# A weight stream in transfers of two neighbouring chunks: rows of 16 KB, three buffers of 2 MB in place of six of 1 MB

### What is the reference?

```python
def first_block(...):
    for l in range(2):
        # modulation, norm, projections; an RWKV-7 branch and a latent-attention branch, merged
        x = x + gate * (merged @ w_o[l])
        # a dense SwiGLU (l = 0), then a mixture of 8 experts, top 2, D_FF_EXPERT = 3584 (l = 1)
        x = x + gate * f
    return rmsnorm(x, norm_final)

def moe_swiglu(h, router_w, router_b, w1, w3, w2):
    logits = (h @ router_w).astype(jnp.float32) + router_b.astype(jnp.float32)
    top_v, top_i = lax.top_k(logits, TOP_K)
    ...
    for e in range(N_EXPERTS):
        out = out + combine[..., e:e + 1].astype(h.dtype) * swiglu(h, w1[e], w3[e], w2[e])
    return out

def second_block(...):
    # a mixer of three branches (Hyena, HGRN2, Fourier), then a mixture of 16 experts of width 512
    x = x + mod_x[5] * ff_x.reshape(B, L, D)
    return rmsnorm_2(x, final_norm_g)
```

### What does the change do?

Two neighbouring chunks lie side by side in DRAM, so that a partition's row is 16 KB, and SyncE copies both with one transfer. One semaphore serves both buffers, and the refill waits until both chunks are used. The place of each chunk in SBUF and the order of the stream are the same. The path for experts with too many tokens reads single chunks out of the new layout.

```diff
-    return out
+    return out.reshape(-1, 2, 128, CHUNK_COLS).transpose(0, 2, 1, 3).reshape(-1, 128, 2 * CHUNK_COLS)
...
-        chunk_in = [signal(f"chunk_in{n}") for n in range(RING)]
+        both_in = [signal(f"chunks_in{n}") for n in range(RING // 2)]
+        chunk_in = [both_in[n // 2] for n in range(RING)]
...
+        ring_flat = ring[:, :, :].rearrange("p r n -> p (r n)")
+
         @block.sync
         def _(sp):
-            for n in range(RING):
-                sp.dma_start(ring[:, n, :], stream_in[n]).then_inc(chunk_in[n].handle, 16)
+            half = RING // 2
+            for m in range(half):
+                sp.dma_start(ring_flat[:, 2 * m * CHUNK_COLS:(2 * m + 2) * CHUNK_COLS], stream_in[m])\
+                    .then_inc(both_in[m].handle, 16)
             with sp.Fori(1, STREAM_CH // RING) as again:
-                for n in range(RING):
-
-                    sp.wait_ge(used.handle, (again - 1) * RING + n + 1)
-                    src = stream_in[bass.ds(again * RING + n, 1), :, :].rearrange("a p n -> (a p) n")
-                    sp.dma_start(ring[:, n, :], src).then_inc(chunk_in[n].handle, 16)
+                for m in range(half):
+
+                    sp.wait_ge(used.handle, (again - 1) * RING + 2 * m + 2)
+                    src = stream_in[bass.ds(again * half + m, 1), :, :].rearrange("a p n -> (a p) n")
+                    sp.dma_start(ring_flat[:, 2 * m * CHUNK_COLS:(2 * m + 2) * CHUNK_COLS], src)\
+                        .then_inc(both_in[m].handle, 16)
...
-    "stream": (STREAM_CH, 128, CHUNK_COLS), "x": (128, KD, S), "ctx": (128, KD, S), "pos": (128, S),
+    "stream": (STREAM_CH // 2, 128, 2 * CHUNK_COLS), "x": (128, KD, S), "ctx": (128, KD, S), "pos": (128, S),
```

More of the change, by code:

```diff
@@ L2017, in build @@
         splitT = flat(gT)[:, 512:768].rearrange("p (c s) -> p c s", c=2)
-        ring_flat = ring[:, :, :].rearrange("p r n -> p (r n)")
         def field(n, P):
@@ L2609, in source @@
             def source(e, j, p, n):
-                return e * (12 * P) + p * 12 + (stream_at + 2 * n + j)
+                return e * (6 * P) + p * 6 + (stream_at + 2 * n + j) // 2
             def by_half(chunk, pe, g, i):
@@ L2633, in _ @@
                                 for n in range(RING):
-                                    src = stream_in[bass.ds(source(e, j, p, n), 1), :, :]
+                                    at = (stream_at + j) % 2 * CHUNK_COLS
+                                    src = stream_in[bass.ds(source(e, j, p, n), 1), :, at:at + CHUNK_COLS]
                                     a.dma_start(fring[:, n, :], src.rearrange("a p n -> (a p) n"))\
```

### What did one profiled run look like?

How to read it: one execution, slowest core, us unless ns; L and a number is a source line. 1 busy time by engine, 2 the same in 40 slices (tenths; PEclk the granted TensorE clock), 3 DMA queues, 4 the chain that set the end, 5 groups by cost and what they waited for, 6 DMA issues and landing times.

```text
span 2696.2 us, 37708 instructions
## 1 busy us (share of the span) xinstructions
PE 2457.6 (91%) x15588; PEld 1521.9 (56%) x15589; DVE 565.0 (21%) x1162; ACT 444.3 (16%) x839; POOL 35.0 (1%) x28
## 2 busy tenths in 40 slices
PE   5999889999999889999999999999966987679896
PEld 3787768888787674444444444444444554553333
DVE  1234221001234232001000100100033137321112
ACT  1123101001223111101010101100112143120001
POOL 0001100000001000000000000000000000000000
PEclk7999899999999899999999999999988998889998
DMA  7335453443335447998999899899941125249994
GB/s 293 138 127 187 159 203 131 151 156 140 126 126 205 171 172 285 385 394 325 387 386 389 329 388 384 330 389 387 390 169 60 53 72 213 84 180 394 377 377 168
DMA packets 91282, 659.15 MB, mean 244 GB/s; under 512 B 10032, under 2 KB 11184, under 8 KB 11568
## 3 DMA queue, kind: packets, MB, share of 16 engines
q1 hardware_dynamic: 89280, 649.11, 61.9%
q10 hardware_dynamic: 1904, 8.56, 0.8%
HBM read 656.58 MB, written 1.05 MB: 244 GB/s over the span
## 4 chain that ended last, share of the span: by engine, by line
PE 84%; DVE 6%; DMA 6%; ACT 2%; issue 2%; SPq 0%; ACTq 0%; DVEq 0%
PE bank L425 81%; DMA ring<-stream_dram 4%; DMA hT<-pos_dram 1%; PE bank L2248 1%; DVE arena L3263 1%; DVE arena L668 1%; DVE arena L3207 1%; DMA hT<-ctx_dram 0%; PE bank L2254 0%; DVE xT L773 0%; PE bank L1027 0%; ACT L753 0%; ACT arena L750 0%; DVE hT L671 0%; PE bank L1586 0%
## 5 line engine op out<-in xcount | busy, mean ns | idle before, releaser
L425 PE MATMUL bank<-ring,arena 128*64 128x512 f32 (+2 forms) x5712 | 1057.8, 527 | 26.4 <-DMA ring<-stream_dram 24.7
L425 PEld LDWEIGHTS bank<-ring,arena 128*64 128x64 f32 (+1 forms) x5712 | 421.5, 137 | 644.9 <-issue 586.6
L425 PE MATMUL bank<-hT,ring 128*128 128x256 f32 (+1 forms) x2432 | 587.4, 402 | 23.9 <-ACT hT L683 14.3
L425 PEld LDWEIGHTS bank<-hT,ring 128*128 128x128 f32 x2432 | 468.0, 193 | 131.5 <-issue 70.9
L425 PE MATMUL bank<-arena 64*64 64x64 f32 (+7 forms) x4784 | 334.5, 260 | 45.2 <-DVE arena L3263 17.2
L425 PEld LDWEIGHTS bank<-arena 64*64 64x64 f32 (+4 forms) x4784 | 282.0, 158 | 124.2 <-issue 63.3
L425 PE MATMUL bank<-arena,ring 128*128 128x256 f32 (+3 forms) x944 | 206.3, 380 | 1.7 <-issue 1.7
L425 PEld LDWEIGHTS bank<-arena,ring 128*128 128x128 f32 (+3 forms) x944 | 171.5, 184 | 34.0 <-issue 4.6
L2295 DVE TENSOR_TENSOR arena<-arena,bank 128x512 f32<-128x512 f32 x28 | 19.3, 688 | 751.6 <-PE bank L425 751.6
L425 PE MATMUL bank<-arena,const 128*128 128x256 f32 (+2 forms) x256 | 73.2, 440 | 44.7 <-ACT arena L646 22.4
L2281 ACT ACT_TABLE_LOAD x28 | 35.9, 1283 | 451.2 <-PE bank L425 451.1
(11 more groups left out here) (356 smaller groups left out, 1155.5 us busy)
## 6 DMA issues: line engine op xcount, KB each, us to landing
ring<-stream_dram SPq DMA_DIRECT2D x618, 1024.0 KB, 6.9
arena<-late_dram ACTq DMA_DIRECT2D x1, 2432.0 KB, 10.5
const<-const_dram ACTq DMA_DIRECT2D x1, 1794.0 KB, 15.8
xT<-x_dram ACTq DMA_DIRECT2D x1, 1024.0 KB, 9.4
late<-late_dram ACTq DMA_DIRECT2D x1, 1024.0 KB, 5.0
hT<-ctx_dram ACTq DMA_DIRECT2D x1, 1024.0 KB, 12.9
out<-arena SPq DMA_DIRECT2D x2, 512.0 KB, 2.6
vec<-vec_dram ACTq DMA_DIRECT2D x1, 936.0 KB, 8.0
```

The source lines that it names most:

```text
L425: return nc.tensor.matmul(out, lhsT, rhs, start=start, stop=stop)
```

### What were the times without the change?

| | us |
|---|---|
| median of 3 runs | 2704.36 (2701.58 to 2707.54) |
| the profiled execution | 2697.94 |
| its span | 2696.2 |
| TensorE busy in the span | 2457.6 (91%) |
| VectorE, ScalarE busy | 565.0 (21%), 444.3 (16%) |
| queue of the stream, share of the 16 DMA engines | 61.9% |
| issue to landing of one chunk, median of 618 | 6.9 |

### Did it help?

Run time went up by 0.9%.

The changed kernel takes 2726.32 us (median of 4 runs, 2721.95 to 2732.2), the kernel before 2703.73 us on the same chip (2701.58 to 2707.54). The ratio is 1.009, 95% interval 1.0067 to 1.0112, so about 24 us were lost where 2 were forecast. The profiled execution took 2721.95 us. That of the kernel before took 2697.94 us, 6 us under its median, so places in the two traces lie up to 6 us further apart than the medians do.

The account below looks back on a forecast made before the run. The prediction took TensorE to bound the first mixture and the chain through the stream the second. Its terms, +1.6 - 1.2 + 0.3 + 1.5 = about +2 us, led from 2704.4 to 2706 us, range 2698 to 2714 us.

Parts of the forecast that it names:

- the start: Before the small loads: ScalarE's awaited third chunk lands one chunk (2.5 us) later, part comes back; +1.5 us.
- the stages that take single chunks: Stages ahead of the mixtures: DMA less than half busy, four chunks kept ahead; 0 to +0.5 us.
- The second mixture: Chain goes through the stream; coarser buffers cost +1.6 us over eight pairs of experts, longer rows return about 1.2 us.
- the refill that waits for the second chunk: Second mixture: buffers freed a matmul or so apart now refill together; about 0.2 us per pair, +1.6 us for eight.
- a faster rate: Second mixture: longer rows raise the rate 0 to 2%; up to -0.3 us per pair, about -1.2 us for eight.
- The first mixture: TensorE busy 139.89 of 140 us, stream keeps up at 387 GB/s; a different cut has nothing to give.

### Why was the prediction wrong?

The forecast was 2706 us, at most 2714, with about +2 us for the change; 2726.3 us were measured. Two terms that it had priced at +1.5 and +0 to 0.5 us, the start and the stages that take single chunks, cost most of it.

**The main cause: pairing starves the stages that take chunks one at a time.** The forecast read there that the DMA is less than half busy and that four chunks stay ahead, and gave 0 to +0.5 us. That step failed. The share is a mean; a burst decides. In the first layer TensorE uses up five chunks in 4.50 us and then needs the next; in the second, it needs five in a burst that took 5.1 us before. With pairs, a refill that could have gone out long before is held until its neighbour is used, and the chunk counts as landed only with its neighbour. In the first layer the chunk that is needed next was issued 11 us ahead of the burst before, and 1.3 us after the burst's begin in the changed kernel. Runs separate the two effects. Holding the refills back alone cost 0.13% (interval -0.01% to 0.27%), with no matmul waiting there. Counting the landing together alone cost 0.05% (-0.07% to 0.16%), with one wait of 1.5 us. Both together, still with 1 MB transfers and 8 KB rows, cost 0.48% (0.33% to 0.62%), or 13 us of the 24, with waits of 4.2 and 1.7 us; the changed kernel waits 4.6 and 1.7 us at the same places. Each half eats slack that the other needs. Of the 13 us, 2.5 are the later issue at the start. The two waits make 5, if the 0.9 us are taken off for which TensorE stood still at the first place anyway. What is left fits the lower clock (granted 0.53 in the 6 us behind the first wait, where the kernel before kept 1.00; from the burst to the next norm TensorE took 7.2 us longer than before, and only 3.3 of them are the longer standstill), but it was not summed up place by place, and a part of it may be no more than how two executions differ.

**The second cause is the start: the forecast was right about the wait, wrong about the loads behind it.** The forecast had ScalarE wait one chunk longer before it issues the small loads (2.5 us) and had part of that come back. The wait measured 2.4 us, and nothing came back: the last small load then took 25.5 us in place of 18.2, and the start ended 9.6 us late. The missing term is 7.3 us from the 16 KB rows. With the rows back at 8 KB and the transfers still of 2 MB, the load took 19.0 us. The two queues take turns by packets, one row of a load being one packet here: the three small loads have 3 x 128 = 384 packets, and while they pass, 384 packets of the stream pass too. The packet records agree: 389 of the stream's went beside the 384 with rows of 16 KB, 404 with rows of 8 KB. By 384 packets it is 6.29 MB at 16 KB and 3.15 MB at 8 KB; the difference, at some 427 GB/s, is 7.4 us. Cutting the constants into two loads of the same bytes delayed the positions by another 4.3 us, against 4.9 by this count. The Trainium skill, in DMA: Bandwidth & Descriptors, section Queues, rings and completion order, says that each DMA engine goes round the queues that have work and changes over only at a packet's end. These runs agree, and show what follows: the queue with the longer packets took more of the bandwidth. That the whole kernel gains the 7 us back when the rows are 8 KB again is not shown: its median was then 2725.6 us.

**The second mixture: a small loss, for another reason.** The forecast charged +0.2 us per pair to the refill that waits for the second chunk, less up to 0.3 us for a faster rate. A pair went from 32.66 to 32.96 us. But with refills held back and 1 MB transfers it took 32.62 and 32.64 us, so holding back is free there. The cost came only with one transfer of 2 MB: 32.91 us with rows of 8 KB. What in the single transfer takes 0.3 us stays open. The rate did rise, from 424 to 431 GB/s, within the 0 to 2% of the forecast, but it brought nothing: with 2 MB transfers and rows of 8 KB the rate was 426 GB/s and a pair no longer. The Trainium skill measures 341 GB/s for a load of 1 MB and 425 for one of 16 MB, issued from GpSimd (DMA: Bandwidth & Descriptors, section Bandwidth). Here several transfers of 1 MB, issued from SyncE, were under way at once and had 424 GB/s already, so there was little for a larger one to win.

**The first mixture: nearly neutral, as forecast.** TensorE was busy 139.3 of 140 us. From its first to its last block the stage took 908.9 us in the changed kernel and 906.3 before, with 3.2 us of matmuls waiting on the stream in place of 0.3. That is a small loss, not the nothing that was forecast, and it is not shown to be the change's: in the other runs with 2 MB transfers these waits came to between 0.3 and 4.5 us, in those with 1 MB transfers and pairing in any form to 1.2 or 1.3.

**What adds up.** As ratios over the kernel before: both halves of the pairing 13 us, one transfer of 2 MB in place of two of 1 MB another 4 us (1.0063 against 1.0048), 16 KB rows another 7 us (1.009 against 1.0063). The first of these is clear of the noise, and so are the other two together (1.0067 to 1.0112 against 1.0033 to 1.0062). How they split is open: by medians, 2 MB transfers with rows of 8 KB lie 22 us over the kernel before, and the rows would be left with under 1 us. The trace shows 6.6 us at the start for the rows, and for the transfer some 2 us in the second mixture and a few waits in the first.

### What carries over to other kernels?

A ring's depth is not its bytes. If a refill waits for two chunks and a chunk counts as landed only with its neighbour, look for the fastest burst of single chunks, not at the mean DMA share; holding refills back was free only where the consumer takes pairs anyway. When a bulk stream and small loads that something waits for share the DMA engines, long rows in the stream and many packets in the small loads both delayed the small ones here. Issued 4.4 us earlier, the small loads landed 4.2 us earlier, so issue them early; fewer and longer packets in them were not tried. And a higher rate at full load need not shorten the wait: here 424 became 431 GB/s, and a pair of experts took 0.3 us more.

### What did the runs show that was not expected?

- Sharing between two DMA queues goes by packets: same bytes in the small loads, 128 more packets, and the last of them landed 29.8 us after its issue in place of 25.5.
- The loads' length was the same at another moment: issued 4.4 us earlier, the position load took 25.65 us against 25.49.
- Two changes that cost 1.4 and 3.5 us alone, neither clear of noise, cost 13 us together.
- A standstill of 4.2 us of TensorE was followed by 6 us at a granted clock of 0.53, nearly all at 1.2 GHz, so that wait cost more than its length. A standstill of 4.6 us in another run was followed by 6 us at 0.72.
- Doubling the row to 16 KB raised the full rate by 1.7% (424 to 431 GB/s).
